# Two transformer blocks on one core: norms and transposes by token tile, a new order of the first loads, twelve rows for the V gathers, the second memory's products moved

## The edit

**Norms by tile.** `rms_norm` becomes `rms_tile(t, ...)`, `layer_norm` becomes `half_stats` and `layer_norm_tile`: each tile has its own root on ACT and is told to PE by itself. The layer norm's scaling goes from three passes (subtract and scale; times g; plus b) to two (`(x - mean) * g`, which needs no root, then `* rstd + b`), and the statistics of each half follow that half's residual add. The norm before the second block starts on tile 0 after tile 0's last step of gathers. PE's `transposes` goes tile by tile; where a bank still holds tile 1's sum over V (`held`), both tiles' transposes wait for tile 1. The last four rows of the swiglu's second product are done for tile 0, then for tile 1. The last norm reads its input where the experts leave it, without the copy, and each tile's output is sent by itself.

**First loads.** SP's order is now: memory tile 0, the vector `g_mem`, memory tile 1, the constants without the masks, the first memory's first weights, then columns, x, `g_mix`, its second weights, the first input weights, the masks. POOL no longer loads `g_mem` and `g_mix`. ACT's root for x comes ahead of its copies of the first memory's products.

**Gathers and the second memory.** The V ring has 12 rows in the slots of `peer_q` 1, 2 and 3; V gathers may start as each of these query groups is done. The unit `mem_kv2` 0 is loaded ahead of the query weights and takes the slot that `peer_q` 2 uses after it; `mem_2_T` is loaded when the merge is done. `vm2` of layer 0 stands between `out1` and h2's transposes, `km2` behind the first group of scores. `v_used` is opened behind h2's transposes.

```diff
     pl.add_unit("sub_keys", ...)                       # now behind memory_unit(0, ("km2", 0, 1))
-    for u in range(3):
+    for u in range(2):
         pl.add_unit(*peer_q(u))
+    pl.add_unit(*peer_q(2), slot=place(("mem_kv2", 0)))
+    pl.add_unit(*peer_q(3), slot=place(("peer_q", 0)))
     U_SLOTS = (place(("w_out", 0)), place(("w_out", 1)))
-    V_SLOTS = (place(("peer_q", 1)), place(("peer_q", 2)))
-    pl.add_unit(*peer_q(3), slot=place(("peer_q", 0)))
-    pl.at += (place("sub_keys") - pl.at) % RING
+    V_SLOTS = tuple(place(("peer_q", u)) for u in range(1, 4))
+    V_FROM = [("pq", 4 * u + 3) for u in range(1, 4)]
+    pl.at += (U_SLOTS[0] - pl.at) % RING
...
         def gather_v(s, k):
-            pool.wait_ge(v_used, s * TOPK + k + 1)
+            n = s * TOPK + k
+            if n < VV and n % (UNIT // D) == 0:
+                pool.wait_ge(product_ready, pl.nth[V_FROM[n // (UNIT // D)]])
+            pool.wait_ge(v_used, n + 1)
...
-        pool.wait_ge(product_ready, pl.nth["pq", 11])
...
-        def transposes(tag, src, nth):
-            pe.wait_ge(normed, 2 * nth)
-            for k in range(KD):
-                bank = begin((tag, k))
-                for t in range(TILES):
-                    ins = pe.transpose(bank[:, t * P:(t + 1) * P], src[:, t, k * P:(k + 1) * P], ident)
-                end(ins, (tag, k))
+        def transposes(tag, src, nth, held=()):
+            for t in range(TILES):
+                pe.wait_ge(normed, TILES * (nth - 1) + t + 1)
+                for k in range(KD):
+                    if k in held and t < TILES - 1:
+                        continue
+                    for u in range(TILES) if k in held else (t,):
+                        bank = begin((tag, k)) if u == 0 else psum[:, pl.bank[tag, k], :]
+                        ins = pe.transpose(bank[:, u * P:(u + 1) * P], src[:, u, k * P:(k + 1) * P], ident)
+                    if t == TILES - 1:
+                        end(ins, (tag, k))
...
+        def layer_norm_tile(t, src):
+            own(dve.bn_aggr(mv[:, 2 * t:2 * t + 2], bn[:, 12 * t:12 * t + 12]))
+            tell(dve.tensor_scalar(stat[:, t:t + 1], mv[:, 2 * t + 1:2 * t + 2], LN_EPS, None, ALU.add), square_ready, n_square)
+            g, b = wait_row(dve, n_row[0]), wait_row(dve, n_row[0] + 1)
+            own(dve.scalar_tensor_tensor(x_tok[:, t, :], src[:, t, :], mv[:, 2 * t:2 * t + 1], g, ALU.subtract, ALU.mult))
             dve.wait_ge(root_ready, n_square[0])
+            own(dve.reciprocal(rstd[:, t:t + 1], rstd[:, t:t + 1]))
+            tell(dve.scalar_tensor_tensor(x_tok[:, t, :], x_tok[:, t, :], rstd[:, t:t + 1], b, ALU.mult, ALU.add), normed, n_normed, True)
...
-        dve.wait_ge(v_used, USED0 + STEPS * TOPK)
         for t in range(TILES):
+            dve.wait_ge(v_used, USED0 + (STEPS - TILES + t + 1) * TOPK)
```

274 lines of the change are left out of this document (142 added, 132 removed).

## What the kernel has to compute

```
# first block
h      = rmsnorm(x, g_mix) @ w_in                 # 50 column blocks of 128
kv_m   = rmsnorm(mem, g_mem) @ w_mem_kv           # first memory
merged = g0*(attention @ p_attn) + g1*(lru @ p_lru) + g2*(memory attention @ p_mem)
x      = x + merged @ w_out
h2     = rmsnorm(x, g_ffn)
q      = h2 @ w_peer_q                            # 8 heads x 2 halves x 128
sc     = q . sub_keys ; idx, gate = two stages of top-16     # 16 experts per token and head
act    = gelu(sum(u_tab[idx] * h2))               # 8*16 rows of 1024 floats per token
x      = x + sum(gate * act * v_tab[idx])         # 8*16 rows of 1024 floats per token
x      = rmsnorm(x, g_final)
# second block, two layers (i = 0, 1)
km, vm = mem_2 @ w_mem_kv_2[i]                    # second memory
x      = layer_norm(ALPHA*x + [self attention | memory attention] @ w_out_2[i])
x      = layer_norm(ALPHA*x + ffn(x))             # i=0: swiglu, i=1: top 2 of 8 experts
```

## The kernel as it stood

| | us |
|---|---|
| median of 3 runs (lowest, highest) | 2581.41 (2579.47, 2582.95) |
| the profiled execution | 2580.23 |
| its span in the profile | 2578.4 |
| PE busy, share of the span | 88% |
| DVE, ACT, POOL busy | 54%, 37%, 19% |

### Its profile

How to read it: one execution, slowest core, us unless ns; L and a number is a source line. 1 busy time by engine, 2 the same in 40 slices (tenths; PEclk the granted TensorE clock), 3 DMA queues, 4 the chain that set the end, 5 groups by cost and what they waited for, 6 DMA issues and landing times. The chain is left out here.

```text
span 2578.4 us, 25810 instructions
## 1 busy us (share of the span) xinstructions
PE 2263.1 (88%) x8710; PEld 1573.3 (61%) x8711; DVE 1400.1 (54%) x2401; ACT 948.3 (37%) x1472; POOL 502.4 (19%) x532
## 2 busy tenths in 40 slices
PE   6999987777777777888899989969999999999994
PEld 4888856422222222366588466648787787787883
DVE  2333327566666665424200020348898898888885
ACT  2153201312121211206000011627676776776672
POOL 0000005477777777500000000000000000000000
PEclk9999999899999999999899989969999999999997
DMA  9334327799999999972343530069999999999991
GB/s 346 123 116 146 106 99 285 277 409 409 409 410 409 409 409 409 376 249 93 105 140 122 188 131 16 1 217 319 350 336 344 341 334 355 331 333 350 336 338 46
DMA packets 354440, 678.45 MB, mean 263 GB/s; under 512 B 13424, under 2 KB 221424, under 8 KB 354096
## 3 DMA queue, kind: packets, MB, share of 16 engines
q1 hardware_dynamic: 278256, 400.19, 46.1%
q0 software_dynamic: 76096, 277.12, 27.5%
HBM read 676.21 MB, written 1.05 MB: 263 GB/s over the span
## 5 line engine op out<-in xcount | busy, mean ns | idle before, releaser
L1166 PE MATMUL psum<-weight_ring,region 128*128 128x512 f32 x1024 | 495.7, 612 | 149.8 <-DMA weight_ring<-in_peer_v,region 136.8
L1812 DVE TENSOR_TENSOR weights_low<-weight_ring,piece_hi 128x2048 fp32r<-128x2048 f32 (+1 forms) x288 | 594.7, 2110 | 51.4 <-ACT piece_hi L954 46.2
L954 ACT ACTIVATE piece_hi<-weight_ring 128x2048 fp32r<-128x2048 f32 (+1 forms) x288 | 499.2, 1768 | 45.0 <-PE psum L1328 34.5
L1166 PEld LDWEIGHTS psum<-weight_ring,region 128*128 128x128 f32 x1024 | 177.0, 190 | 468.1 <-issue 429.7
L1663 DVE CUSTOM_DVE_ANT_0 weight_ring<-weight_ring,psum 128x1024 f32<-128x1024 f32 x224 | 273.6, 1221 | 215.2 <-DMA weight_ring<-in_peer_u,region 215.2
L1043 PE MATMUL psum<-actT,weight_ring 128*128 128x256 f32 x1488 | 326.6, 380 | 1.9 <-ACT actT L736 1.9
L1043 PEld LDWEIGHTS psum<-actT,weight_ring 128*128 128x128 f32 x1488 | 282.7, 190 | 41.7 <-ACT actT L736 3.2
L1315 PE MATMUL psum<-piece_hi,tokens_hi 128*128 128x512 f32 x704 | 285.4, 405 | 7.0 <-DVEq L1861 4.2
L1317 PE MATMUL psum<-piece_hi,tokens_low 128*128 128x512 f32 x704 | 278.4, 395 | 0.0
L1316 PE MATMUL psum<-weights_low,tokens_hi 128*128 128x512 f32 x704 | 278.3, 395 | 0.0
L697 POOL DMA_INDIRECT weight_ring<-in_peer_u,region x256 | 250.0, 977 | 139.6 <-issue 67.3
(11 more groups left out here) (270 smaller groups left out, 2177.2 us busy)
## 6 DMA issues: line engine op xcount, KB each, us to landing
weight_ring<-in_w_exp_in SPq DMA_DIRECT2D x176, 1024.0 KB, 11.7
weight_ring<-in_w_exp_out SPq DMA_DIRECT2D x48, 1536.0 KB, 7.1
weight_ring<-in_w_in SPq DMA_DIRECT2D x12, 2048.0 KB, 10.0
weight_ring<-in_w_ffn_in SPq DMA_DIRECT2D x22, 1024.0 KB, 7.1
weight_ring<-in_w_exp_out SPq DMA_DIRECT2D x8, 2048.0 KB, 9.6
weight_ring<-in_w_out SPq DMA_DIRECT2D x6, 2048.0 KB, 7.9
weight_ring<-in_w_in_fox SPq DMA_DIRECT2D x5, 2048.0 KB, 7.9
weight_ring<-in_w_ffn_out SPq DMA_DIRECT2D x6, 1536.0 KB, 6.4
```

The costliest lines, as they stand in the source:

```text
L954: act.activation(dst, src, ACT.Copy).then_inc(e_hi, 1)
L1166: ins = pe.matmul(psum[:, peer_bank(t, half), :], diag[:, k, :], v_ring[:, k % UV, 512 * half:512 * half + 512], start=(s < TILES and k == ...
L1812: dve.tensor_tensor(low_of(n), piece(n), hi_of(n).bitcast(F32), ALU.subtract).then_inc(e_low, 1)
```

## Forecast, written ahead of the run

Bound stage by stage by the wait ending last: DMA in the gathers, PE in the tail. Terms −9 −24.6 +0 +4 −4.3 −22.6 −3.5 = −60.0 took 2580.2 to 2520.2, median 2521 us; range 2504 to 2540.

## Timing with the edit

The kernel now needs 2.5% less time.

| | before | after |
|---|---|---|
| median (lowest, highest), us | 2581.07 (2579.47, 2582.95), 4 runs | 2517.82 (2515.85, 2518.66), 4 runs |
| ratio, 95% interval | | 0.9754 (0.9737 to 0.9770) |
| span of the profiled run, us | 2578.4 | 2516.2 |

2521 was forecast, with a range of 2504 to 2540. The change takes 62.2 us from the span of the profiled runs. Six places in the program cut the span into stages. Each line gives the place's start in both traces, and what the stage that ends there gained by itself.

What follows compares the result with a forecast made beforehand.

Steps and rivals of the forecast that it cites:

- First loads and norms: Kernel start to the input projection: earlier memory tile 0 gives 7.0 us and ACT's earlier root 2.0, −9 in all.
- The root: Before the input projection: ACT's root for x ahead of its copies leaves an estimated 5.7 us instead of 7.7, −2.0.
- Entry: From out1 to the first sum over V: vm2 fills PE's norm wait, the 17.11 us weight wait goes; −24.6 us.
- The cover: Query weights 2 and 3 load under other groups' products: landings forecast 0.7 us late and 2.1 early.
- rival 1: Query groups before the sums: late query weights, number 3 landing at 456, cost PE 28 us; 2549 us, 12%.
- Steady stretch: Gathers from 480 to 1060 us: same bytes and full DMA share, so pairs stay at 2.54 us; 0.
- Rivals 2 and 3: Steady gathers: ring of 12 reaches POOL's pace, 2509 us, 8%; or more rows spoil DMA's pace, slower than before, 4%.
- Tail: Last sums over V: two w_swa units loading beside the gathers slow them to 2.0 us a row; +4 us.
- Norm before the second block: Sums' end to second block's first product: tile 0's half done beside PE leaves 8.4 us of 12.7; −4.3.
- Last norm and output: Kernel end: no copies, two scalings a tile and a half-size last transfer; −3.5 us, bounds −2 to −5.
- Three layer norms: Second block, PE's three norm waits: by tile and with two scalings, −7.3, −8.0 and −7.3 us; −22.6 in all.
- Experts: Router's first product to the last norm: loads wait for the router's input, so the stage moves as a whole; 0.

## Review

### Why the prediction held, point by point

**First loads and norms: −9.0 forecast, −10.76 measured.** The memory's first product came 7.4 earlier (7.0 forecast), and putting the loads back took 5.6 of it away. What sets it is not what I had: I had the norm at 15.4 and the weights at 13 to 14, but the last eviction behind the norm ended at 14.1, and the weights landed 12.3 us after their issue at 2.60, at 14.9. So the 7.0 came out near by luck: the norm was faster than I had it and the weights slower. The root gave twice what I had: from the end of the values to the input projection I had 5.7 us instead of 7.7; it is 3.5 (30.50 + 13.90 to 47.93), −4.2, because both tiles' norms of x were done by 25.4 and their transposes wait for nothing. The memory's own products took 0.9 longer, which makes up the sum.

**Entry: −24.6 forecast, −24.46 measured**, and the mechanism is the one forecast: with the second memory back, the wait of 18.89 and the two products return. Two sizes inside are off and cancel. The queries start 0.5 us late against the stage's beginning instead of 1.87. The first group then takes 15.74 instead of 14.08, for which I had no term: windows of 5 us of the changed kernel, and of the kernel before,

```profile
360.00:365.00 5.00, 5.00 (x18) 4.10 (x17) 0.00 (x0) 0.31 (x1) 0.00 (x0) 0.69 0.00 0
365.00:370.00 5.00, 5.00 (x25) 4.41 (x24) 0.00 (x0) 0.46 (x2) 0.00 (x0) 1.00 0.00 0
```
```profile
365.00:370.00 5.00, 3.89 (x18) 3.62 (x19) 1.44 (x2) 2.97 (x8) 0.00 (x0) 0.63 0.01 3
370.00:375.00 5.00, 5.00 (x25) 4.41 (x24) 0.00 (x0) 0.38 (x1) 0.00 (x0) 1.00 0.00 0
```

show the granted clock at 0.69 in the first products' window. Before, the low window (0.63) held the transposes. In seven of the experiments the group took 14.05 behind the same wait, so this is not the same in every kernel (below).

**The cover: rival 1 fell.** Both query units were issued together, at 384.5 and 384.9, and took 11.6 and 25.7 us to landing, so they were there at 396.1 and 410.6; PE wanted them at 400.6 and 417.0 and waited for neither. I had the issue right against the end of `km2`, but not the crowd: I priced the loads at 17.0 and 30.5, from rows in which gathers were already under way, and here the first gather was issued at 386.3, behind both. So the cover was 4.5 and 6.4 us, not 0.7 short and 2.1. What it is worth, the moved keys showed: 16.25 us of wait.

**Steady stretch: 0 forecast, 0 measured**, to the gather: 428 in 540 us before and after. The Trainium skill ("DMA: Bandwidth & Descriptors", section "Anatomy of one DMA — SWDGE (gpsimd) path") gives each transfer a fixed part of about 2.0 us, which I had set against this term. No run here shows that more transfers in flight hide more of it: with 16 gathers in the rings a pair takes 2.523 us, and with 20 the same. Rivals 2 and 3 both fall with these windows, and with the ring of 8 rows, whose time stays.

**Tail: +4 forecast, +2.9 measured.** The way is the one forecast; the size was too large. I took 2.0 us a row for 29.7 us. In the middle of the tail that is what the gathers got: 3.11 MB from 1050 to 1062, 259 GB/s where I had 261. But from 1043 to 1056 they still moved 3.85 MB, 296 GB/s, and over the whole tail the 21 rows take 1.87 on the mean (39.23 / 21) against 1.73 without weights. The two loads landed 18.9 and 32.9 us after their issue, the second later than the 29.7 I had. The reserve of 4 rows, which I had as the reason for the lower bound, is worth nothing.

**Norm before the second block: −4.3 forecast, −4.80 measured** (7.96 us left where I had 8.4). **Last norm and output: −3.5 forecast, −4.52 measured.** DVE's part is 9.2 us (2503.99 to 2511.91 + 1.28) where I had 9.5. From there to the end of the span are 3.0, where 4.3 lay behind the output's issue before and the half transfer was to save 0.6. Of these two norms only the last one's passes were put back (three passes cost it 2.4); the rest of both is read from the two traces alone. The first and the last of DVE's instructions there, in the timeline of the changed kernel, which answers the earlier trace rows:

```profile
2503.99 1.42 DVE L1437 BATCH_NORM_STATS2 small<-work_tok 128x6 f32<-128x512 f32 x2 [16.25 <-DVEq L1887]
...
2511.91 1.28 DVE L1447 SCALAR_TENSOR_TENSOR x_tok<-x_tok,small,rows 128x1024 f32<-128x1024 f32 x1
```

**Three layer norms: −22.6 forecast, −21.33 measured.** Each norm itself gave more than forecast (from the last add to the next product the first went from 15.9 to 7.4, −8.5 instead of −7.3; the second from 15.2 to 6.1, −9.1 instead of −8.0; the third from 16.0 to 7.6, −8.4 instead of −7.3), and again products behind them took part of it back: the swiglu's first matrix, 704 records, took 154.71 us instead of 152.62, and the second block's first 32 records 8.86 instead of 7.17. Of these two the second stands at a mean granted clock of 0.78 in the window of 1090 to 1098, and 1.00 in the window that answers it before.

**Experts: 0 forecast, +0.81 measured**; what it is was not looked into. In sum the errors are −1.76, +0.14, −1.64, +1.27, +0.81, −1.02: no stage was wrong by more than 2 us, and the total of 2.2 is what is left of them. Inside the stages larger misses cancel (the root 2.2, the three norms 3.4), so part of the closeness is luck. The median came out 3.2 below 2521: beside these 2.2, I had added 1.2 for the distance of the median from the profiled run, which after the change is −0.2.

### What to carry to other kernels

Read each wait for what ends it last, and move into it work that is ready; what the hole swallows is gained in full only if the loads that the moved work needs have other products over them, which a kernel that moves the work by one group shows (here 18.8 us at once). In a stretch that the DMA fills, neither deeper rings nor an earlier consumer count, but bytes (here with POOL's own pace only 0.7% behind): look where the DMA runs short of them and fill that, and keep other loads out of the stretch behind it, where gathers are what the end waits for. Norms cut by tile pay where the second tile's chain is all that stands behind the last product, and they need each tile's root to be free of other work, or the second tile waits twice.

### What the runs showed of the hardware that was not expected

A row of 2 KB costs the DMA engines more than half of one of 4 KB. With both kinds of gathers at 4 KB the engines' share is 1.03 at 2.523 us a pair, 2.60 us of their time; with V at 2 KB it is 0.91 at 2.506, 2.28. So a gather of 128 rows of 4 KB takes 1.30 of it, and, if a U gather costs the same in both kernels, one of 2 KB 0.98, three quarters, for half the bytes.

The same short wait cost products in some kernels and none in others. The changed kernel's PE waits 1.89 us ahead of its first query group; from 360 to 365 that group ran at a mean granted clock of 0.69, between the levels of 1.2 and 2.4 GHz, and it took 15.74 us, 1.7 more than the 14.08 before. Five kernels with this order took 15.74. In seven others the group stands behind the same wait (1.89 to 1.92 us) and took 14.05, with the clock at 1.00; this one has the three passes:

```profile
360.32 14.05 PE L1085 MATMUL psum<-actT,weight_ring 128*128 128x256 f32 x64 [1.89 <-ACT actT L768]
```
```profile
360.32:365.32 5.00, 5.00 (x23) 4.43 (x24) 0.00 (x0) 0.39 (x1) 0.00 (x0) 1.00 0.00 0
```

So the wait alone does not decide it, and what does stays open here; a difference of 1.7 us between two kernels can come from this and not from the edit. Behind the wait of 16.25 for weights a group lost 2.4 (16.35 against 13.98). Where the low clock lies on products, a shortened wait gives back less than its length, as at the second block's first records (8.86 instead of 7.17).
